# Turning cached latents with VectorE and SyncE transfers instead of TensorE, in a one-core hybrid decoder step

## The edit

TensorE's transposes of latents and ScalarE's copies of them are gone. VectorE transposes half a sample (8 pages) in 32x32 blocks, in two instructions of 1024 elements a partition, and SyncE carries the blocks to their partitions with 16 transfers between places of SBUF, 32 partitions by two runs of 1 KB each, 64 KB in all. The turned halves lie in the two slots of the weight ring, so the first two output weights are loaded only when the key products are done with the slots. Latents get a third buffer. The keys of a page come out in another order of positions, and the exponentials go through 16 small ScalarE instructions a sample, to put the probabilities back in the order of the latents. The rotary scores are computed once a sample by eight matmuls, each on 64 rows and 32 columns of the array, with the queries as weights and 256 positions moving, and one VectorE transpose of 512 elements a partition turns them. The loops over samples are written out in full on every engine that had one.

```diff
+TURN_AHEAD = {4: 0, 5: 1}
+TURN_START = {1: (1, 0), 2: (1, 1), 10: (2, 0), 11: (2, 1), 14: (3, 0), 15: (3, 1)}
+TURN_STEPS = {5: (2, 0), 6: (2, 1), 13: (3, 0), 14: (3, 1)}
 ...
-        latT = scr[:, 0:1024].rearrange("p (u g c k) -> p u g c k", u=2, g=2, c=2)
-        sqd = scr[:, 1024:2048].rearrange("p (u n) -> p u n", u=2)
+        lat2 = pt[:, 0:16, :].rearrange("p a t -> p (a t)")[:, 0:4096].rearrange("p (j n) -> p j n", j=PAGES)
+        latb = [lat0, lat1, lat2]
+        blocks = scr[:, 0:SLOT].rearrange("p (j g b) -> p j g b", j=8, g=8)
+        latT = [ring[:, s, :].rearrange("p (c i w n) -> p c w i n", c=2, i=4, w=2) for s in range(2)]
+        rot = xc[:, 4:8, :].rearrange("p a t -> p (a t)")[:, 0:512].rearrange("p (j n) -> p j n", j=PAGES)
+        sqd = [btok[:, :, :].rearrange("p a n -> p (a n)"), QR[:, :, :].rearrange("p a t -> p (a t)")[:, 0:512]]
 ...
+            def load_latents(b, places, first=0, end=PAGES):
+                i = b % 3
                 for j in range(first, end):
-                    done = lat_low[u] if j < PAGES // 2 else lat_high[u]
-                    sp.dma_start(latb[u][:, j, :], one("lat", places[j])).then_inc(done.sem, 16)
+                    done = lat_low[i] if j < PAGES // 2 else lat_high[i]
+                    sp.dma_start(latb[i][:, j, :], one("lat", places[j])).then_inc(done.sem, 16)
+            def spread(l, n):
+                sp.wait_ge(*turned(l, 2 * n + 2))
+                if n < 2:
+                    sp.wait_ge(*pj_mm(l, TILE_ORDER.index(31 + 2 * n) + 1))
+                else:
+                    sp.wait_ge(*k_mm(l, 8 * (n - 1)))
+                for i in range(4):
+                    rows_i = blocks[32 * i:32 * i + 32].rearrange("p (c q) g b -> p q c (g b)", c=2)
+                    for q in range(4):
+                        to = ring[32 * q:32 * q + 32, n % 2, :].rearrange("p (c i n) -> p i c n", c=2, i=4)
+                        sp.dma_start(to[:, i], rows_i[:, q]).then_inc(latT_in[n % 2].sem, 16)
 ...
-                load_values(l, 0)
                 load_latents(1, places)
-                sp.wait_ge(*rows_saved(l, 16))
-                load_rows(l, 0)
-                load_states(l, 1, 1, 0)
-                load_rows(l, 1)
-                with sp.Fori(0, NB // 2 - 1) as i:
-                    for u in range(2):
-                        b = 2 * i + (2 + u)
-                        places = places_of(l, b)
-                        sp.wait_ge(*cx_mm(l, b - 1))
-                        load_latents(u, places, 0, PAGES // 2)
-                        load_values(l, b - 1)
-                        load_latents(u, places, PAGES // 2, PAGES)
-                        load_states(l, 2 * i + (2 + u), u, i + 1)
-                        load_rows(l, 2 * i + (2 + u))
-                sp.wait_ge(*cx_mm(l, NB - 1))
-                load_values(l, NB - 1)
+                for b in range(NB):
+                    if b + 2 < NB:
+                        places = places_of(l, b + 2)
+                    if b:
+                        spread(l, 2 * b + 1)
+                    if b + 1 < NB:
+                        load_states(l, b + 1, (b + 1) % 2, (b + 1) // 2)
+                        spread(l, 2 * b + 2)
+                    if b:
+                        sp.wait_ge(*cx_mm(l, b))
+                    else:
+                        sp.wait_ge(*k_red(l, 9))
+                    load_values(l, b)
+                    if b + 2 < NB:
+                        load_latents(b + 2, places)
+                    if b + 1 < NB:
+                        load_rows(l, b + 1)
 ...
-                        tile = min(2 * RING_IN[at - 2] + a, IN_TILES - 1)
-                        free = pj_mm(l, TILE_ORDER.index(tile) + 1)
+                        free = k_mm(l, PAGES * NB - 8 * (1 - m))
 ...
-            def turn(l, b, u, g):
-                pe.wait_ge(*t_sb(l, 8 * b + g))
-                for q in range(2):
-                    for c in range(2):
-                        last = nc.tensor.transpose(ps[:, 0, (2 * q + c) * P:(2 * q + c + 1) * P],
-                                                   latb[u][:, 2 * g + q, c * P:(c + 1) * P], ident)
-                last.then_inc(t_mm.sem, 1)
             def keys(l, b, u, g):
-                pe.wait_ge(*t_sb(l, 8 * b + (g + 1)))
+                if g % 4 == 0:
+                    pe.wait_ge(*latT_in[g // 4](l, 16 * 16 * (b + 1)))
                 for q in range(2):
                     j = 2 * g + q
                     pe.wait_ge(*k_sq(l, PAGES * b + (j - 1)))
                     at = 2 * u
                     for half in range(2):
                         for c in range(2):
-                            last = mm(ps[:, 1 + 2 * (j % 2) + half, 0:258], latT[:, g % 2, q, c, :],
+                            last = mm(ps[:, 1 + 2 * (j % 2) + half, 0:258], latT[j // 8][:, c, j % 8 // 4, j % 4, :],
                                       wk[:, 2 * c + half, at:at + 258], start=c == 0, stop=c == 1)
                     last.then_inc(k_mm.sem, 1)
-                mm(ps[:, 5 + u, 8 * g:8 * g + 8], kr[:, u, g, :],
-                   qrs[:, bass.ds(b, 1), :].rearrange("p o h -> p (o h)"), start=True, stop=True).then_inc(pair_mm.sem, 1)
+            def rotary(l, b, u):
+                pe.wait_ge(*kr_in[u](l, 16 * 16 * (b // 2 + 1)))
+                pe.wait_ge(*rot_out(l, b))
+                for half in range(2):
+                    r = slice(ROPE * half, ROPE * (half + 1))
+                    for c in range(4):
+                        last = mm(ps[32 * c:32 * c + 32, 5 + half, 0:256], qrs[r, b, :], kr[r, u, c::4, :],
+                                  start=True, stop=True)
+                last.then_inc(rot_mm.sem, 1)
 ...
-            def sample(l, b, u, before, pages_now, pages_next):
-                if before is not None:
+            def sample(l, b):
+                u = b % 2
+                if b:
                     pe.wait_ge(*mx_in(l, b - 1))
                 pe.wait_ge(*q_in(l, b + 1))
-                pe.wait_ge(*kr_in[u](l, 16 * 16 * pages_now))
                 for g in range(8):
-                    if g == 3:
-                        pe.wait_ge(*lat_high[u](l, 16 * 8 * pages_now))
-                    if g < 7:
-                        turn(l, b, u, g + 1)
-                    elif pages_next is not None:
-                        pe.wait_ge(*lat_low[1 - u](l, 16 * 8 * pages_next))
-                        turn(l, b + 1, 1 - u, 0)
-                    if g == 3 and before is None:
+                    if g == 1:
+                        rotary(l, b, u)
+                    if g == 3 and not b:
                         no_context(l)
-                    if g == 4 and before is not None:
-                        context(l, before, 1 - u)
+                    if g == 5 and b:
+                        context(l, b - 1, 1 - u)
                     keys(l, b, u, g)
 ...
-            def copy_pair(l, b, g):
-                act.wait_ge(*t_mm(l, 8 * b + (g + 1)))
-                act.wait_ge(*pair_mm(l, 8 * b + (g - 1)))
-                fn(latT[:, g % 2], ps[:, 0, :], ACT.Copy).then_inc(t_sb.sem, 1)
 ...
-            def exps(l, b, u):
-                act.wait_ge(*s_sub(l, b + 1))
-                act.wait_ge(*cx_mm(l, b))
-                fn(probz[:, :, bass.ds(4 * b, 8)], prob8[:, u], ACT.Exp, scale=MLA_SCALE)
-                fn(probxz[:, :, bass.ds(b, 2)], probx2[:, u].rearrange("p m h c -> p (m h) c"), ACT.Exp, scale=X_SCALE)
-                fn(owns[:, bass.ds(b, 1), :].rearrange("p o h -> p (o h)"), sm[:, u, 24:28], ACT.Exp, scale=MLA_SCALE
-                   ).then_inc(p_exp.sem, 1)
+            def exps(l, b, u, q):
+                if not q:
+                    act.wait_ge(*s_sub(l, b + 1))
+                    act.wait_ge(*cx_mm(l, b))
+                by_page = prob8[:, u].rearrange("p (w i) h -> p i w h", i=4)
+                to = probz[32 * q:32 * q + 32, :, 4 * b:4 * b + 8].rearrange("p (w g) h -> p g w h", g=4)
+                for g in range(4):
+                    fn(to[:, g], by_page[32 * g:32 * g + 32, q], ACT.Exp, scale=MLA_SCALE)
+                if q == 3:
+                    fn(probxz[:, :, b:b + 2], probx2[:, u].rearrange("p m h c -> p (m h) c"), ACT.Exp, scale=X_SCALE)
+                    fn(owns[:, b, :], sm[:, u, 24:28], ACT.Exp, scale=MLA_SCALE).then_inc(p_exp.sem, 1)
 ...
+            def turn(l, n, part):
+                b, half = n // 2, n % 2
+                if not part:
+                    dve.wait_ge(*(lat_high if half else lat_low)[b % 3](l, 16 * 8 * (b // 3 + 1)))
+                    if n:
+                        dve.wait_ge(*latT_in[(n - 1) % 2](l, 16 * 16 * ((n - 1) // 2 + 1)))
+                first = 8 * half + 4 * part
+                nc.vector.transpose(blocks[:, :, 4 * part:4 * part + 4, :].rearrange("p j g b -> p g j b"),
+                                    latb[b % 3][:, first:first + 4, :].rearrange("p g (j a) -> p g j a", j=8)
```

(94 more changed lines are left out.)

45 lines of the change are left out of this document (22 added, 23 removed).

## What the kernel has to compute

```python
# past_lat (8, 2048, 256) and past_kr (8, 2048, 64) are gathered by a page table
all_lat = jnp.concatenate([past_lat, c_kv], axis=1)
k_nope = rms_norm(jnp.einsum('bkr,rhd->bkhd', all_lat, w_uk), kn_nope_g)   # 4 heads of 128
s = (einsum('bqhd,bkhd->bhqk', q_nope, k_nope) + einsum('bqhr,bkr->bhqk', q_rope, all_kr)) * scale
p = softmax(s)
ctx = einsum('bhqk,bkc->bqhc', p, all_lat)
```

## Where the time went without the edit

| | before |
|---|---|
| median of 3 runs | 1344.62 us (1343.32 to 1344.86) |
| profiled execution | span 1343.0 us |
| PE busy | 1278.3 us, 95% |
| VectorE (DVE) busy | 601.4 us, 45% |
| ScalarE (ACT) busy | 429.1 us, 32% |
| GpSimd (POOL) busy | 241.4 us, 18% |
| DMA | 185.73 MB, mean 138 GB/s |
| chain that ended last | PE 83%, issue 5%, DVE 4%, DMA 3% |

### One profiled run, no edit

The page is one execution under the profiler, slowest core; times in us unless marked ns, Lnnn a source line. Parts: engine busy times, 40 slices in busy tenths (PEclk is TensorE's granted clock), DMA queues, the critical chain, the costliest instruction groups (busy, mean ns, idle before and its releaser), DMA issues.

```text
span 1343.0 us, 22139 instructions
## 1 busy us (share of the span) xinstructions
PE 1278.3 (95%) x6876; PEld 1059.5 (79%) x6876; DVE 601.4 (45%) x1329; ACT 429.1 (32%) x1031; POOL 241.4 (18%) x442
## 2 busy tenths in 40 slices
PE   7999999799999999999999999988998999999897
PEld 6876877688788888877888867766787888888685
DVE  2252125445555555562223601435374555555612
ACT  2221125124344444431013212422443444444300
POOL 1110041001132233300111102400102333321010
PEclk9999899899999999998999989989998999999999
DMA  6665332236155555502467544303452444444142
GB/s 216 171 217 152 138 111 66 81 94 221 52 174 168 172 172 172 172 17 94 142 198 212 182 161 124 100 23 112 147 183 86 162 156 160 155 161 154 33 130 91
DMA packets 91032, 185.73 MB, mean 138 GB/s; under 512 B 16635, under 2 KB 52260, under 8 KB 86966
## 3 DMA queue, kind: packets, MB, share of 16 engines
q1 hardware_dynamic: 60710, 104.48, 23.4%
q0 software_dynamic: 25632, 71.85, 17.8%
q10 hardware_dynamic: 4608, 8.39, 1.7%
HBM read 170.74 MB, written 13.93 MB: 138 GB/s over the span
## 4 chain that ended last, share of the span: by engine, by line
PE 83%; issue 5%; DVE 4%; DMA 3%; SPq 1%; ACT 1%; POOLq 1%; DVEq 1%; POOL 0%; ACTq 0%; PEldq 0%
PE ps L659 25%; PE ps L559 22%; PE ps L1001 9%; PE ps L646 4%; PE ps L677 2%; PE ps L752 2%; PE ps L760 2%; PE ps L593 2%; PE ps L798 1%; DMA ring<-in_weights 1%; DMA states<-in_mlC 1%; PE ps L585 1%; PE ps L637 1%; PE ps L874 1%; SPq L311 1%
## 5 line engine op out<-in xcount | busy, mean ns | idle before, releaser
L659 PE MATMUL ps<-wk,scr 128*128 128x258 f32 x2048 | 470.6, 383 | 0.0
L659 PEld LDWEIGHTS ps<-wk,scr 128*128 128x128 f32 x2048 | 381.1, 191 | 53.7 <-issue 3.3
L559 PE MATMUL ps<-uT,ring 128*128 128x264 f32 (+1 forms) x1344 | 308.7, 393 | 1.9 <-DVE uT L1477 0.9
L559 PEld LDWEIGHTS ps<-uT,ring 128*128 128x128 f32 (+1 forms) x1344 | 249.2, 191 | 54.2 <-issue 8.1
L1331 DVE TENSOR_REDUCE ssq<-scr 128x4 f32<-128x512 f32 x256 | 170.9, 682 | 163.0 <-ACT scr L1071 162.3
L454 POOL DMA_DIRECT2D ring<-in_weights x122 | 65.3, 536 | 631.6 <-PE ps L559 378.2
L1071 ACT ACTIVATE scr<-ps 128x512 f32<-128x512 f32 x256 | 151.7, 593 | 2.3 <-DVE ssq L1331 2.3
L502 POOL DMA_DIRECT2D kr<-in_krope x256 | 135.0, 528 | 88.6 <-issue 75.7
L1068 ACT ACTIVATE raws<-ps 128x4 f32<-128x4 f32 x256 | 44.2, 173 | 292.1 <-PE ps L659 292.1
L1001 PE MATMUL ps<-pt,ring 128*128 128x264 f32 x512 | 119.0, 396 | 4.4 <-DVEq L1786 4.4
L1001 PEld LDWEIGHTS ps<-pt,ring 128*128 128x128 f32 x512 | 99.8, 196 | 22.3 <-DVEq L1786 4.7
(11 more groups left out here) (325 smaller groups left out, 1255.7 us busy)
## 6 DMA issues: line engine op xcount, KB each, us to landing
ring<-in_weights POOLq DMA_DIRECT2D x120, 512.0 KB, 4.1
lat<-in_lat SPq DMA_DIRECT2D x256, 128.0 KB, 3.2
rows<-rowscr SPq DMA_DIRECT2D x16, 1024.0 KB, 7.5
lat<-in_weights SPq DMA_DIRECT2D x8, 1024.0 KB, 4.9
kr<-in_krope POOLq DMA_DIRECT2D x256, 32.0 KB, 2.1
uT<-in_memv SPq DMA_DIRECT2D x16, 512.0 KB, 5.5
uT<-in_memk SPq DMA_DIRECT2D x16, 512.0 KB, 5.9
states<-in_ssm SPq DMA_DIRECT2D x16, 256.0 KB, 4.0
```

The costliest lines, as they stand in the source:

```text
L559: last = mm(ps[part, bank, 0:T], w[:, k, 0:ROPE] if m == KR else w[:, k, :], u3[:, k, :], start=k == 0, stop=k == KT - 1)
L659: last = mm(ps[:, 1 + 2 * (j % 2) + half, 0:258], latT[:, g % 2, q, c, :], wk[:, 2 * c + half, at:at + 258], start=c == 0, stop=c == 1)
```

## Measured

Run time went up by 10.8%.

The changed kernel takes 1490.51 us (median of four runs, 1486.19 to 1493.37) against 1344.32 us for the kernel before: a ratio of 1.108, 95% interval 1.106 to 1.111. The forecast was 1306 us, between 1278 and 1350.

The account below looks back on a forecast made before the run. TensorE was taken to bound the kernel at 35 us a sample; at 32.5 us, with SyncE's chain level with TensorE's 31, 2.5 us a sample or 40 us are saved, some 3 us lost per layer: 1306 us, between 1278 and 1350.

Parts of the forecast that it names:

- What bounds the kernel before: Sample stage: TensorE never idles and sets the pace, eight pairs of pages and a context giving 35 us a sample.
- What the change takes from TensorE: Sample stage: 0.61 us from each pair, 4.9 us a sample; TensorE alone then needs 31 us, 4 us less.
- The new rotary scores: TensorE, once a sample: 16 instructions in corners should cost back 0.5 to 1.0 us.
- SyncE as a serial chain: SyncE's issues and waits in a sample sum to 26 to 32 us, right at TensorE's 31; 32.5 us taken.
- The two groups of 16 transfers: SyncE, each sample: two spreads of 16 transfers between partitions, 5.3 to 8 us each.
- The register loads of 16 page numbers: SyncE, each sample: counted within 2 us for the rest of the transfers and its register loads.
- The latents: SyncE, each sample: issuing the latent loads takes 8 us.
- The wait for landing and turning: Ahead of SyncE's next spread: landing of the second spread, 3 us, and two VectorE turns at about 1.2 us each.
- The other side: Transfers between partitions issue or land slower than loads, VectorE waits: 37 us a sample, 1375 us; slower by over 0.2%: 0.14.
- 40 us saved and 3 us lost in each layer: Samples save 2.5 us each, 40 us in all; late chain filling and VectorE's turns in the recurrence lose some 3 us per layer.
- ScalarE's removed copies pay for the small exponentials: ScalarE: the time of the copies taken away covers the added small exponentials; no size given.

## Review

### Why the prediction was wrong

The main cause of the measured 1490.5 us is the number of transfers that SyncE must issue, 32 a sample at 0.64 us each, in one stream with 9.2 us of register reads. That stream takes 46.2 us a sample, where TensorE needs some 32. With one of the 16 transfers of a half sample left in, the kernel took 1312.7 us; with all the bytes moved, but in four straight transfers instead of 16, 1322.9 us. The count is worth some 168 us, the bytes about 10. The straight transfers leave the blocks in the wrong partitions; with all 16 carried to their places, but half of them issued by ScalarE (and a sample's page numbers read with one load), a sample took 33.9 us and the kernel 1345.7 us. So it is the one issuing engine, and not the way between partitions.

**What bounds the kernel before: right.** TensorE was busy without a gap, 35.24 us a sample.

**What the change takes from TensorE: right.** I put the new pace of TensorE at 31 us a sample. With SyncE unburdened (one transfer of 16) a sample took 31.8 us. The new rotary scores, eight matmuls on eight parts of the array, were put at 0.5 to 1.0 us and took 0.66 us.

**SyncE as a serial chain: the right mechanism, far too small.** The prediction summed SyncE's work for a sample (issues, register loads, the wait for landing and turning) to 26 to 32 us and took 32.5 us a sample; it is 46.2 us. Two terms failed, the price of an issue and the register loads.
- The two groups of 16 transfers were put at 5.3 to 8 us each, by the 0.33 us of a state load and the 0.50 us of a latent load, both from DRAM. They take 10.3 and 10.9 us, since a transfer from SBUF to SBUF takes SyncE 0.60 us and a gap. One run a partition instead of two left it at 0.63 us (1488.7 us), four times the size left it at 0.61 us. Together this is 5 to 11 us of the error.
- The register loads of 16 page numbers were put, together with the single transfers, at 2 us. They take 9.2 us, and the single transfers about 3, so this is 10 us of the error. With one load for 16 values the 9.2 us shrank to 5.2 us, a sample from 46.2 to 42.6 us, and the kernel took 1450.0 us. In the kernel before SyncE was busy with issues for 12.2 us of a sample (404.35 to 416.55 us) and, by the 0.54 us of the changed kernel, with registers for 8.7, so of 35.2 us some 14 were idle and nothing of this showed in the time. A list of issues doesn't show register instructions; they have to be counted from the code.
- The latents take 8.8 us where 8 was taken. The wait for landing and turning is 4.0 us between two issues, less than the 5.4 I summed. These two about cancel.

**The other side.** The strongest way to a slower kernel was named as 37 us a sample, 1375 us in all, by transfers that issue or land slower. Issue it was; the transfers land in 2.1 us. The sample that came is 9 us beyond even that case. With the bounds of the sum at TensorE's own pace, a chance of 0.14 for slower was far too low: a serial chain that is put level with the bound has as much room above it as below, and every term left small or unpriced (registers, gaps) pushes one way.

**Costs that the prediction left out or put too low.** Its own terms, 40 us saved and 3 us lost in each layer, add up to 1311 us, 5 more than the 1306 that it states. The 3 us were too few: with one transfer of 16, so without SyncE's chain, the first samples of a layer and its edges still added 7 us a layer more than in the kernel before. The prediction also said that ScalarE's removed copies pay for the small exponentials. By busy time they do. At the end of each layer they stand alone between the last maximum and the output, and 16 of them delay the output by about 3.3 us. Putting one in their place took 13.6 us off the kernel with four straight transfers (1322.9 to 1309.3 us), of which 6.5 us lie at the layers' ends. The part from the last key product to the output grew by 13.1 us in two layers. In the kernel with one exponential TensorE's wait for VectorE's maxima was still 5.4 us instead of 3.0, which I put down to two multiplications of 1.26 us that stand later in VectorE's order. This last step was read off the traces and not tried.

**The clock.** The mean granted clock over a middle sample fell from 1.00 (2.4 GHz throughout) to between 0.85 and 0.89 (part of the time at 1.2 GHz), where TensorE stood still for 11.7 to 12.5 us in each sample. The mean of a key matmul rose from 383 to 403 ns; the median stayed at 381, and the slowest took 801. That it adds little, as SyncE sets the pace, is an argument and not a test. With TensorE's long waits gone (half of the issues given to ScalarE, or half of the pages on each way) the clock of a middle sample is back at 1.00.

**What the idea is worth.** With half of the issues given to ScalarE the kernel took 1345.7 us, level with the kernel before. Through DRAM in five transfers it took 1565.8 us, for a write took 12 to 16 us to complete. With VectorE and SyncE turning half of the pages and TensorE the other half, the softmax of the sample before placed later, and the last sample left to TensorE, it took 1306.3 us, ratio 0.973 (0.971 to 0.974). There both TensorE (32.9 us a sample, no wait) and SyncE (some 26 us, by its issues and the registers) are well filled. The rotary scores on eight parts of the array gave 1331.3 us by themselves, so 25 of the 38 us gained come with the shared turning of pages. That the result equals the forecast's 1306 us is chance: it is another kernel. A layout in which a turned page keeps its natural order was not tried.

### What to carry to other kernels

Before work is moved to an engine that only issues transfers, write its ledger: each transfer at the issue time of its own kind (here 0.61 to 0.64 us from SBUF to SBUF, 0.33 to 0.50 us from DRAM), each register load (0.54 us), each wait. Here the count of transfers cost, and their size hardly did. Slack in the kernel before hides prices that the change will have to pay. If the ledger comes level with the bound, try to move half of the work: here that, together with the new rotary scores, took 38 us off, where moving all of it added 146.

### What the runs showed of the hardware

- An issue from SBUF to SBUF takes 0.60 us on SyncE (median) whether it moves 64 KB over 32 partitions, in one run or two, or 256 KB over 128 partitions; a DRAM load issued right behind one also shows 0.58 us instead of 0.33.
- Where ScalarE shared these issues, the median issue stayed at 0.60 us on SyncE and took 0.61 us on ScalarE; the median landing rose from 2.1 us to 3.3 and 3.5 us.
- On SyncE a value read into a register takes 0.26 us, and what follows it another 0.25 us with its gaps; 16 values in one load take 0.97 us, and the 0.25 us stay.
- A block of 1 MB written from SBUF to DRAM in four transfers was complete 12.1 to 15.6 us after the start of its last issue (ten cases), while 1 MB read back landed in 4.9 us (median).
- GpSimd's maximum over partitions has a busy time of 0.39 us in the profile, but in the kernel before it was ready 7.7 to 8.2 us after its input, and 13.1 and 14.0 us in the first sample of each layer; in the changed kernel it took 7.7 to 14.5 us. The profile calls the time between "issue".
